# A decoder layer on eight cores: transposes of the RWKV pass by DMA in place of TensorE

### Which function is being tuned?

```python
u = rms_norm(h, norm1_w)                      # tokens x 1024
p = u @ w_in                                  # the mixer's share: r, k, v, decay, a, gate
p = p + (shift_right(p, 1) - p) * mu
kk = k * k_k / norm(k * k_k)                  # per head of 64
k  = k * (1 + (a - 1) * k_a)
def rwkv7_step(S, inp):                       # 8 heads, S is 64 x 64
    r, w, k, v, a, b = inp                    # a = -kk, b = kk * a
    sa = einsum('bhij,bhj->bhi', S, a)
    S = S * w[:, :, None, :] + sa[..., None] * b[:, :, None, :] + v[..., None] * k[:, :, None, :]
    return S, einsum('bhij,bhj->bhi', S, r)
```

### Which lines change?

The transposes of the tokens (8 of 128x128 a chunk) and of the operands (16 a chunk) on TensorE, and their evictions from PSUM by ScalarE and VectorE, are replaced by transposing DMAs issued from the sync engine's queue: one a chunk for the tokens, one for V and K, one for A and B. A, B, K and V of a block lie in one tile, chunk by chunk. The token tiles grow from two to four, norms move by some pieces, and the stores of y and the loads of x are issued in the order of the steps.

```diff
+    utok_all = alloc(es_y)("utok", [128, NU, D], BF16)
...
-    At = [sb("At%d" % p, [128, 4, 512], BF16) for p in range(2)]
-    Bt = [sb("Bt%d" % p, [128, 4, 512], BF16) for p in range(2)]
-    Kt = [sb("Kt%d" % p, [128, 4, 512], BF16) for p in range(2)]
-    Vt = [sb("Vt%d" % p, [128, 4, 512], BF16) for p in range(2)]
+    ZV, ZK, ZA, ZB = range(4)
+    Zt = [sb("Zt%d" % p, [128, 4, 16, 128], BF16) for p in range(2)]
...
-    AB = [sb("AB%d" % c, [128, 3, 512], BF16) for c in range(2)]
-    KV = [[sb("KV%d%d" % (p, c), [128, 2, 512], BF16) for c in range(2)] for p in range(2)]
+    tokT = [[sb("tok%d%d" % (p, c), [128, 16, 128], BF16) for c in range(2)] for p in range(2)]
...
         def x_sums(t, i):
-            return x_part(t, i, 0, 0, 18)
+            now = x_two(0, 2 * i) if t == 0 and i < 2 else []
+            return now + (x_two(t + 1, 0) if i == 16 else []) + (x_two(t + 1, 2) if i == 19 else [])
         def x_scaled(t, i):
-            return x_part(t, i, 1, 0, 19)
+            now = x_two(0, 2 * i) if t == 0 and i < 2 else []
+            return now + (x_two(t + 1, 0) if i == 17 else []) + (x_two(t, 2) if t > 0 and i == 0 else [])
         def x_turned(t, i):
-            if t > 0 and i == 0:
-                return [(t, c) for c in range(min(SBS[t][1], 2))]
-            return x_part(t, i, 2, 1, None)
+            now = x_two(0, 2 * i - 2) if t == 0 and i in (1, 2) else []
+            return now + (x_two(t + 1, 0) if i == 18 else []) + (x_two(t, 2) if t > 0 and i == 1 else [])
...
         def rwkv_pe(e, q):
-                if x_turned(t, i):
-                    for _, c in x_turned(t, i):
-                        q.wait_ge(*u_tok[t, c])
-                        b = ringR.take(q, ("x", t, c), (u_Tv if c % 2 else u_Ta, (t, c))).bitcast(BF16)
-                        for dk in range(8):
-                            ins = e.transpose(b[:, dk * 128:(dk + 1) * 128], utok[x_index(t, c) % 2][:, dk * 128:(dk + 1) * 128], ident[:, :])
-                        p_x.done(ins, (t, c))
...
                 for cc in proj_of(t, i):
-                    q.wait_ge(*u_Ta[t, n - 1 - (n - 1) % 2])
-                    if n > 1:
-                        q.wait_ge(*u_Tv[t, n - 1 if n % 2 == 0 else n - 2])
+                    for c in range(n):
+                        q.wait_ge(*u_T[c][t, c])
...
-                    if k == x:
-                        q.wait_ge(*d_Bt[t, 3])
-                        q.wait_ge(*d_Kt[t, 3])
-                        for z, pairs in enumerate(((At[p], Bt[p]), (Kt[p], Vt[p]))):
-                            b = ringR.take(q, ("tk", ch, z), (tk, (ch, z))).bitcast(BF16)
-                            for m, src in enumerate(pairs):
-                                for hp in range(4):
-                                    ins = e.transpose(b[:, (4 * m + hp) * 128:(4 * m + hp + 1) * 128], src[:, hp, c * 128:(c + 1) * 128], ident[:, :])
-                            p_tk.done(ins, (ch, z))
...
                     if lev < len(cs):
                         ch = ch0 + cs[lev]
                         q.wait_ge(*m_Ak[ch])
-                        q.wait_ge(*tk[ch, 1])
+                        q.wait_ge(*tk_vk[par][lev][ch])
...
+                        q.wait_ge(*tk_ab[par][x][ch])
                         b = ringR.take2(q, ("TU", ch), (e_TU, ch))
-                        fill(b[:, 0, :], TT[x], f3, A_tok[x], h1)
+                        fill(b[:, 0, :], TT[x], f3, A_tok[par][x], h1)
...
         def rwkv_act(e, q):
-                            ins = e.activation(out=uT[:, :, c * 128:(c + 1) * 128], in_=ringR["x", t, c].bitcast(BF16).rearrange("p (k t) -> p k t", k=8), func=AF.Copy)
...
-                    if k == x:
-                        for z, dst in enumerate((both(AB[x], par), KV[par][x][:, :, :])):
-                            ins = e.activation(out=dst, in_=ringR["tk", ch, z].bitcast(BF16).rearrange("p (m c) -> p m c", m=2), func=AF.Copy)
-                            tk.done(ins._wait_ge(*p_tk[ch, z]), (ch, z))
...
         def rwkv_dve(e, q):
-                            ins = e.tensor_copy(out=uT[:, :, c * 128:(c + 1) * 128], in_=ringR["x", t, c].bitcast(BF16).rearrange("p (k t) -> p k t", k=8))
...
         def rwkv_sp(e, q):
-            kept = HALO_CH
-            for xi in range(NXB, NCH):
-                q.wait_ge(*u_tok[X_SEQ[xi - NXB]])
-                load(xi)
...
+            def turn_x(t, c):
+                if t > 0:
+                    q.wait_ge(*p_pj[t - 1, proj_order(t - 1)[-1]])
+                q.wait_ge(*u_tok[t, c])
+                u_T[c].done(e.dma_start_transpose(out=uT[:, :, c * 128:(c + 1) * 128], in_=utok[x_index(t, c) % NU]), (t, c))
+
+            def turn_chunks(pr, z, sig):
+                t, j, par, cs = pr
+                n = ALL_PAIRS.index(pr)
+                if n >= 2:
+                    t2, _, _, cs2 = ALL_PAIRS[n - 2]
+                    q.wait_ge(*(p_ya if is_full(t2) else p_A)[SBS[t2][0] + cs2[-1]])
+                q.wait_ge(*d_Bt[t, 3])
+                q.wait_ge(*d_Kt[t, 3])
+                for x, c in enumerate(cs):
+                    src = Zt[t % 2][:, c, 4 * z:4 * z + 8, :].rearrange("p h t -> p (h t)")
+                    sig[par][x].done(e.dma_start_transpose(out=tokT[par][x][:, 4 * z:4 * z + 8, :], in_=src), SBS[t][0] + c)
+
+            for prev, pr, k, pieces in STEPS:
+                if pr is not None:
+                    n = ALL_PAIRS.index(pr)
+                    if pr[1] == 0 and k == 0:
+                        turn_chunks(pr, ZV, tk_vk)
+                        turn_chunks(pr, ZA, tk_ab)
+                    if k == 6 and n + 1 < len(ALL_PAIRS) and ALL_PAIRS[n + 1][0] == pr[0]:
+                        turn_chunks(ALL_PAIRS[n + 1], ZV, tk_vk)
+                        turn_chunks(ALL_PAIRS[n + 1], ZA, tk_ab)
+                if prev is not None and is_full(prev[0]):
+                    for j, c in enumerate(prev[3]):
+                        if k == 2 * j + 4:
+                            store(SBS[prev[0]][0] + c)
+                for t, i in pieces:
+                    for s, c in x_turned(t, i):
+                        turn_x(s, c)
+                    for s, c in x_scaled(t, i):
+                        xi = x_index(s, c)
+                        if xi + NXB < NCH:
+                            q.wait_ge(*u_tok[s, c])
+                            load(xi + NXB)
```

More of the change, by code:

```diff
@@ L117 @@
     matmul = transpose = activation = tensor_tensor = tensor_scalar = scalar_tensor_tensor = same
-    tensor_copy = tensor_reduce = reciprocal = tensor_tensor_scan = memset = dma_start = drain = wait_ge = same
+    tensor_copy = tensor_reduce = reciprocal = tensor_tensor_scan = memset = dma_start = dma_start_transpose = drain = wait_ge = same
     then_inc = _wait_ge = same
@@ L171, in build_program @@
     NY = 6
+    NU = 4
     es_y = contextlib.ExitStack()
     yrw = alloc(es_y)("yrw", [128, NY, 4, 128], BF16)
-    alloc(es_y)("ypad", [128, 17408 - NY * 1024], mybir.dt.uint8)
+    utok_all = alloc(es_y)("utok", [128, NU, D], BF16)
+    utok = [utok_all[:, i, :] for i in range(NU)]
+    alloc(es_y)("ypad", [128, 17408 - NY * 1024 - NU * 2 * D], mybir.dt.uint8)
     es_a = contextlib.ExitStack()
@@ L187, in build_program @@
     xb = [sb("xb%d" % i, [128, D]) for i in range(NXB)]
-    utok = [sb("utok%d" % i, [128, D], BF16) for i in range(2)]
     st = sb("st", [128, 16])
@@ L207, in build_program, with by_token @@
     kf = [kf_all[:, i, :] for i in range(2)]
-    At = [sb("At%d" % p, [128, 4, 512], BF16) for p in range(2)]
-    Bt = [sb("Bt%d" % p, [128, 4, 512], BF16) for p in range(2)]
-    Kt = [sb("Kt%d" % p, [128, 4, 512], BF16) for p in range(2)]
-    Vt = [sb("Vt%d" % p, [128, 4, 512], BF16) for p in range(2)]
+    ZV, ZK, ZA, ZB = range(4)
+    Zt = [sb("Zt%d" % p, [128, 4, 16, 128], BF16) for p in range(2)]
     gC = [sb("gC%d" % p, [128, 4, 9]) for p in range(2)]
-    AB = [sb("AB%d" % c, [128, 3, 512], BF16) for c in range(2)]
-    KV = [[sb("KV%d%d" % (p, c), [128, 2, 512], BF16) for c in range(2)] for p in range(2)]
+    tokT = [[sb("tok%d%d" % (p, c), [128, 16, 128], BF16) for c in range(2)] for p in range(2)]
     TU = [sb("TU%d" % c, [128, 3, 512], BF16) for c in range(2)]
-    A_tok, TA = ([tile[c][:, 0, :] for c in range(2)] for tile in (AB, TU))
-    B_tok, Ul = ([[tile[c][:, 1 + p, :] for c in range(2)] for p in range(2)] for tile in (AB, TU))
-    K_tok, V_tok = ([[KV[p][c][:, z, :] for c in range(2)] for p in range(2)] for z in range(2))
+    def by_token(z):
+        return [[tokT[p][c][:, 4 * z:4 * z + 4, :].rearrange("p h t -> p (h t)") for c in range(2)] for p in range(2)]
+    V_tok, K_tok, A_tok, B_tok = (by_token(z) for z in (ZV, ZK, ZA, ZB))
+    TA = [TU[c][:, 0, :] for c in range(2)]
+    Ul = [[TU[c][:, 1 + p, :] for c in range(2)] for p in range(2)]
     Mc = [[sb("Mc%d%d" % (p, c), [128, 2, 256], BF16) for c in range(2)] for p in range(2)]
@@ L231, in build_program @@
     Vf = albuf[:, :, 256:512]
```

(105 more changed lines are left out.)

4 lines of the change are left out of this document (removed).

### Where does the old version spend its time?

The page is one execution under the profiler, slowest core; times in us unless marked ns, Lnnn a source line. Parts: engine busy times, 40 slices in busy tenths (PEclk is TensorE's granted clock), DMA queues, the critical chain, the costliest instruction groups (busy, mean ns, idle before and its releaser), DMA issues.

```text
span 2281.6 us, 64795 instructions; the slowest of 8 cores (2187.4 to 2281.6 us)
## 1 busy us (share of the span) xinstructions
PE 1730.7 (76%) x26844; PEld 1069.2 (47%) x26844; DVE 1355.5 (59%) x2223; ACT 1300.8 (57%) x2535; POOL 589.5 (26%) x1009
## 2 busy tenths in 40 slices
PE   0587787787877777777776267888658999999897
PEld 0255555556665555555555133444324444444453
DVE  2666856766666776677666334454337657574663
ACT  2577877776766676656764166544136355453541
POOL 0331331332222222122211013343742022121221
PEclk9798888787877878877787568999779999999998
DMA  5001101100000000000000532441867010202011
GB/s 181 32 25 40 39 4 39 40 3 13 21 23 23 23 25 7 23 23 26 7 7 7 172 116 55 102 107 41 134 135 144 28 65 29 83 10 93 21 45 39
DMA packets 60594, 117.07 MB, mean 51 GB/s; under 512 B 7232, under 2 KB 35648, under 8 KB 60288
## 3 DMA queue, kind: packets, MB, share of 16 engines
q1 hardware_dynamic: 29760, 92.84, 11.8%
q0 software_dynamic: 30528, 19.90, 6.4%
HBM read 110.72 MB, written 21.89 MB: 58 GB/s over the span
## 4 chain that ended last, share of the span: by engine, by line
PE 40%; ACT 20%; DVE 19%; issue 9%; POOL 5%; DMA 4%; SPq 1%; ACTq 0%; DVEq 0%; POOLq 0%
PE pall L564 10%; PE pall L1819 7%; PE pall L600 5%; PE pall L1807 4%; PE pall L1324 3%; POOL actT L1999 2%; PE pall L1390 2%; ACT NL L900 2%; PE pall L622 2%; POOL wu L1293 2%; ACT hd L1874 2%; ACT cA L1874 2%; DVE t L1006 2%; DMA albuf<-w_in 1%; DVE TT L1031 1%
## 5 line engine op out<-in xcount | busy, mean ns | idle before, releaser
L1807 PE MATMUL pall<-u2T,wu 128*128 128x512 bf16 (+1 forms) x1760 | 361.3, 363 | 4.0 <-DVE cA L1952 2.2
L564 PE MATMUL pall<-uT,w_in_bf 128*128 128x256 bf16 (+2 forms) x1552 | 261.3, 328 | 8.3 <-DVE S L1067 5.5
L1807 PEld LDWEIGHTS pall<-u2T,wu 128*128 128x128 bf16 x1760 | 169.0, 98 | 170.9 <-issue 14.4
L564 PEld LDWEIGHTS pall<-uT,w_in_bf 128*128 128x128 bf16 x1552 | 155.3, 107 | 103.5 <-issue 44.7
L1819 PE MATMUL pall<-w_dn_bf,actT 128*128 128x512 bf16 x792 | 174.9, 383 | 12.5 <-POOL actT L1999 6.7
L1874 ACT ACTIVATE cA<-pall,cb,cw 128x510 f32<-128x510 f32 (+1 forms) x110 | 78.8, 734 | 174.1 <-PE pall L1807 133.4
L900 ACT ACTIVATE NL<-pall 128x1024 bf16<-128x1024 f32 x172 | 166.4, 1020 | 12.4 <-PE pall L600 11.5
L844 ACT ACTIVATE tmp<-pall,pc 128x256 f32<-128x256 f32 (+2 forms) x194 | 100.0, 528 | 127.2 <-PE pall L564 124.6
L1141 POOL COPY carry<-tmp 128x1 f32<-128x1 f32 x194 | 36.3, 187 | 526.8 <-ACT tmp L844 525.8
L600 PE MATMUL pall<-NL 64*64 64x64 bf16 (+1 forms) x6192 | 136.9, 200 | 39.9 <-ACT kf L918 14.2
L600 PEld LDWEIGHTS pall<-NL 64*64 64x64 bf16 x6192 | 123.9, 117 | 71.7 <-issue 71.0
(11 more groups left out here) (241 smaller groups left out, 4137.6 us busy)
## 6 DMA issues: line engine op xcount, KB each, us to landing
xb<-xl SPq DMA_DIRECT2D x43, 512.0 KB, 4.0
hb<-hmid SPq DMA_DIRECT2D x37, 512.0 KB, 3.3
wu<-w_up POOLq DMA_DIRECT2D x176, 64.0 KB, 3.1
xbc<-xl SPq DMA_DIRECT2D x20, 512.0 KB, 9.1
hmid<-xrc SPq DMA_DIRECT2D x19, 512.0 KB, 3.8
out<-hb SPq DMA_DIRECT2D x18, 512.0 KB, 2.6
w_dn_bf<-w_down POOLq DMA_DIRECT2D x22, 256.0 KB, 15.6
kbuf<-w_in SPq DMA_DIRECT2D x4, 896.0 KB, 6.2
```

What stands on the lines that cost most here:

```text
L564: ins = e.matmul(b[:, 0:W], w_in[:, dk, cc * 128:(cc + 1) * 128], uT[:, dk, 0:W], start=(dk == 0), stop=(dk == 7))
L1807: ins = e.matmul(bm[:, 0:W], wu[fc][:, dk, wo:wo + 128], u[:, dk, 2:2 + W], start=(dk == 0), stop=(dk == 7))
```

### How long did it take before?

| what | before |
|---|---|
| median of 3 runs | 2290.72 us (2283.85 to 2337.82) |
| profiled execution, its own time | 2283.03 us |
| span of its slowest core (core 5) | 2281.6 us |
| spans of cores 0 to 3 | 2234.5, 2280.8, 2254.7, 2189.0 us |
| spans of cores 4 to 7 | 2239.4, 2281.6, 2247.0, 2187.4 us |
| TensorE busy, core 5 | 1730.7 us (76%) |
| VectorE busy | 1355.5 us (59%) |
| ScalarE busy | 1300.8 us (57%) |
| GpSimd busy | 589.5 us (26%) |
| chain that ended last | PE 40%, ACT 20%, DVE 19%, issue 9% |

### Did it help?

Change in run time: +0.79%.

The changed kernel takes 2307.57 us (median of 16 runs) beside 2291.5 us for the kernel before (16 runs): a ratio of 1.0079, 95% interval 1.0055 to 1.0102, so it is slightly slower. The forecast was 2,215 us. Some executions of each of these kernels take 1 to 3% longer, with a lower granted clock on one half of the chip; the ratios leave them out, the medians don't.

What follows compares the result with a forecast made beforehand. In the RWKV pass TensorE was taken as close to the bound, ScalarE next to it. Some 80 of at most 120 us gained, less 0 to 20 us for queued tokens, gave 2,215 us, range 2,145 to 2,360.

Steps and rivals of the forecast that it cites:

- at most 120 us of transposes: RWKV pass, TensorE: 16 operand and 8 token transposes a chunk gone, 43 x (1.85 + 0.95) us, the most it can give.
- the 42 us: RWKV pass, chain of waits: the operands' transposes are 3.5% of 1,190 us, the least gain.
- two thirds of the 120, some 80 us: RWKV pass: expected gain, as both busiest engines, TensorE and ScalarE, get lighter.
- 110 us less on ScalarE: RWKV pass: ScalarE loses 43 x (1.02 + 1.02) us of evictions and 22 of the tokens at 1.02 us.
- 3 to 5 us to land: Queue: each 256 KB transposing transfer; three a chunk need 9 to 15 of its 28 us, off the path.
- Its rival: Queue: transfers over 9 us make TensorE wait; at 11 us, time 2,400 us; slower by over 2% given 0.28.
- the right tight spot: Four-chunk block: two token transfers queue behind four of operands; their projection comes two to three steps of some 5 us later.
- 0 to 20 us: Four-chunk blocks: amount taken off the gain for the tokens' transfers queued behind the operands'.

Runs made afterwards that it cites:

- A filler meant for that wait: Kernel with the tokens' transfers ahead of the operands', plus 28 unused transposes of weights before the last T block of step 6, two-chunk stage: 2306.46 us, ratio 1.0082.

### Why was the prediction wrong?

**The gain, where it failed.** The prediction took at most 120 us of transposes off TensorE, at least the 42 us that the operands' transposes had in the chain of waits, and expected two thirds of the 120, some 80 us, since both of the busiest engines get lighter. This step is the one that failed: the gain is nil, below even the floor of 42. With the transposes and their evictions gone and, past the first blocks, no transfers in their place, the kernel took 2283.9 us beside 2287.9 for the kernel before, a ratio of 1.000 (0.998 to 1.002).

**The main cause: about half of TensorE's saved time came back as slower matmuls.** Without the dense transposes the granted clock fell, in the two-chunk stage of core 0 from 0.81 to 0.75. A pair of chunks lost 4.6 us of transposes there, but the same remaining work took 50.6 us in place of 48.7. That is 2.0 of the 4.6 us given back; 2.1 us became idle time, and 0.5 us shortened the pair (72.6 to 72.1 us). On core 4, with the same work, the three parts are 2.5, 1.7 and 0.4 us. In the nine four-chunk blocks of core 3 that ran without transfers, 7.9 us of transposes left a block, 4.2 came back as slower work at a clock of 0.77 in place of 0.83, 0.6 became idle time, and the block got 3.1 us shorter (83.7 to 80.7). That the clock does its part is shown by the reverse: 24 useless transposes a chunk put back brought it to 0.82, the projection's matmul fell from 315 to 298 ns, and 4.9 us of added work cost the pair 0.9. The prediction priced the transposes by their own duration and left the clock of everything else where it was.

**The idle time: work that lay in a wait, and the moved norms.** The tokens' transposes, 1.6 us a pair, stood where TensorE otherwise waits for VectorE to update the state S. With them gone the wait is there: 0.1 us a pair before, 1.9 without transposes. And the changed kernel squares the next tokens on ScalarE before the last key norm and not behind it; TensorE's waits for these norms grew from 1.6 to 3.0 us a pair. The prediction has neither. No run moved the norms back, so what they cost in time is open; the growth of their wait, 1.4 us of a pair's 72, is an estimate of the most.

**The evictions: no gain seen, and no proof that they were free.** The prediction counted 110 us less on ScalarE as half of the reason for its two thirds. With transposes on TensorE but no evictions, pairs and blocks took 73.0 and 83.8 us, against 72.6 and 83.6 in the kernel before. But that kernel has the moved norms as well, which may have eaten a gain. In the chain of waits of the kernel before, from 50 to 1,240 us, the evictions add up to 1.9%, 22 us, beside 4.5% for the transposes, 53 us. Neither share came out as time: what stands in the chain is not a least gain, when another wait or a slower clock takes its place.

**What more clock would give stays open.** In the two-chunk stage TensorE waits 4 us a pair for a PSUM bank that VectorE frees behind the norm of the last pair's output, before the change as after it. A filler meant for that wait ended behind it, so no run here holds the clock up without adding work to the path. Whether matmuls at the upper level alone would shorten a pair is not shown.

**The transfers, mostly as thought, the queue worse.** The prediction gave a transfer 3 to 5 us to land; the operands' took 4.1, the tokens' 6.1. Its rival, a transfer of over 9 us, TensorE waiting on the queue and a time of 2,400 us, did not come. It named the right tight spot, the tokens of a four-chunk block behind four transfers of operands, and took off 0 to 20 us. On the slowest core the blocks lost 24 us in all, and some 20 of these are the transfers': 413.8 us before, 438.1 changed, 418.3 without transfers past the first blocks. With the tokens' transfers moved ahead, 11 of these came back and the kernel took 2291.7 us beside 2287.9 (1.0033). On core 3 a block of four takes 87.5 us, 85.4 with the tokens ahead, 81.3 without transfers past the first blocks: 4.1 us a block remain that are due to the transfers and not to that order.

**Sum on the slowest core**, to the last pair: 5 us lost at the start, where the first tokens now come by way of the queue, 24 us lost in the blocks, 13 us gained from there, together 16 us. The medians differ by 16. So the time came out as a gain of nearly nothing, less the transfers' cost in the blocks.

### What carries over to other kernels?

Where TensorE's granted clock lies well below 1 and moves within a stage, small dense work on it is not priced by its duration: look at what the clock does right behind it, and price its removal with the remaining matmuls at the lower level. Look also at what TensorE waits for next to that work: what fills a wait is worth nothing when it goes. Before adding transfers to a queue, write down what stands ahead of the most urgent one: issue times of 1.3 to 2 us each count, not only the landing. When a change also moves other steps, time it once with those moves alone; here that run is missing.

### What did the runs show of the hardware?

A transposing transfer of 256 KB between tiles on the chip landed in 4.1 us (operands) and 6.1 us (tokens), beside 4.5 us for a plain load of twice the size from HBM. The queue's share of the 16 DMA engines rose from 11.8% for 92.84 MB to 22.5% for 126.67 MB, so by estimate, if the other transfers took as long as before, a byte of these held the engines about 2.5 times as long. The Trainium skill, "Advanced Engine Details and Errata" (X-Bar Transpose), says that such transfers are as fast as regular ones on this chip; here, by these numbers, they were not, though no run moved the same bytes both ways. On the issuing queue one took a median of 1.3 us, the tokens' 2.0, where a plain load takes 0.5. Issue rows of the changed kernel on core 5 (start, length, how many):

```profile
374.20 0.99 SPq L1168 DMA_DIRECT2D xb<-xl  x2
375.28 4.40 SPq L1189 DMA_TRANSPOSE uT<-utok  x2
379.97 6.93 SPq L1201 DMA_TRANSPOSE tok<-Zt  x4
387.00 1.05 SPq L1168 DMA_DIRECT2D xb<-xl  x2
388.10 5.40 SPq L1189 DMA_TRANSPOSE uT<-utok  x2
```

While such transfers run, TensorE shows gaps of 3 to 4 us in the midst of a run of matmuls, for which the profile shows no other engine as the cause. With the tokens first, on core 3 (who waited, total, times, longest), then one such gap:

```profile
PE pall L697 <- issue: 14.3, 4, 3.8
...
708.14 0.26 PE L697 MATMUL pall<-tok 64*64 64x64 bf16 x1 [3.84 <-issue]
```

Eight operand transfers were issued from 702.0 us on at that place. From 200 to 1,200 us such gaps add up to 56 us on that core, against 24 in the kernel before and 22 without transfers, where the longest is 2.0 us. Shorter ones come without transfers too, up to 2.5 us on core 7. That TensorE's instructions come late because the transfers hold the DMA engines is a guess; no run tested it, and it may be part of the 4.1 us a block.
